# Residual and shared output kept in token rows as the accumulators' first values, ranks ahead, one comparison per tile for the one-hot rows

## The edit

The residual is transposed to token rows (`x1_row`) and stored as the first values of accumulator 0; ScalarE scales these rows by the inverse root and GpSimd multiplies by the gain, which gives the rows for the gather. The shared down product swaps its operands, so that it comes out in token rows, and is stored as the first values of accumulator 1. The tail adds the two accumulators only. The ranks are in the third shared chunk, the row transposes are spread from the first to the third. The one-hot rows of a tile are two broadcast comparisons; ScalarE multiplies the lanes by the token numbers, and four buffers replace two. The diff is cut to its core:

```diff
-                if 3 <= n < 3 + NT + 1:
-                    for a in range(2):
-                        sp.dma_start(acc_d[a][(n - 3) * P:(n - 2) * P, :], zeros[:]).then_inc(filled, 16)
...
+                if n == END + 2:
+                    sp.wait_ge(out_read, KC)
+                    sp.dma_start(gf_row[:], i["g_ffn_row"]).then_inc(wp_in, 16)
...
+                sp.dma_start(acc_d[0][n * P:(n + 1) * P, :], x1_row[:, n % X1_ROWS]).then_inc(x1_out[n % X1_ROWS], 16)
+                sp.wait_ge(rows_made, n + 1)
...
-                sp.dma_start(res_d[k], res1[:, k, :]).then_inc(res_out[min(k, 2)], 16)
+            for n in range(NT):
+                sp.wait_ge(sd_read, n + 1)
+                sp.dma_start(acc_d[1][n * P:(n + 1) * P, :], shared_row[:, n, :]).then_inc(res_out[min(n, 2)], 16)
...
-            def h2_rows(k):
-                pool.wait_ge(done, END)
-                nc.gpsimd.tensor_scalar(h2[:, k], res1[:, k], g_ffn[:, k:k + 1], None, ALU.mult).then_inc(h2_made, 1)
+            def normed_rows(n):
+                pool.wait_ge(rows_scaled, n + 1)
+                if n == 0:
+                    pool.wait_ge(wp_in, 16 * (G + 2))
+                nc.gpsimd.tensor_tensor(rows[:, n % 2], rows[:, n % 2], gf_row[:], ALU.mult).then_inc(rows_made, 1)
...
-                h2_rows(k)
             nc.gpsimd.memset(gate_rows[:], 0.0).then_inc(gates_made, 1)
+            for n in range(3):
+                normed_rows(n)
+            split_weights(pool, END + 2)
+            for n in range(3, 6):
+                normed_rows(n)
+            shared_gate(0)
+            for n in range(6, NT):
+                normed_rows(n)
+            split_weights(pool, END + 3)
+            pool.wait_ge(rows_made, NT)
             nc.gpsimd.memset(xg[0][:], 0.0).then_inc(emptied, 1)
-            split_weights(pool, END + 2)
-            shared_gate(0)
-            split_weights(pool, END + 3)
...
-                        last = nc.tensor.transpose(slots[2][:, k * P:(k + 1) * P], h2[:, k, n * P:(n + 1) * P], ident[:])
+                        last = nc.tensor.transpose(slots[2][:, k * P:(k + 1) * P], res1[:, k, n * P:(n + 1) * P], ident[:])
...
-                pe.wait_ge(numbered, n + 1)
+                pe.wait_ge(lanes_scaled, n + 1)
                 for k in range(TOP_K):
-                    last = nc.tensor.matmul(slots[3][:, 0:P], lane_id[n % 2][:, k, :], block_oh[n % 2][:, k, :],
+                    last = nc.tensor.matmul(slots[3][:, 0:P], lane_id[n % HOTS][:, k, :], block_oh[n % HOTS][:, k, :],
...
-                w = slice(n * 2 * P + f * P, n * 2 * P + (f + 1) * P)
+                x = slice(n * P, (n + 1) * P)
                 for h in range(NH):
-                    t = slice(h * HALF, (h + 1) * HALF)
-                    to = sd_slot(n)[:, t]
-                    nc.tensor.matmul(to, sdn_hi[:, w], sh_hi[:, f, t], start=(f == 0), stop=False)
-                    nc.tensor.matmul(to, sdn_hi[:, w], sh_lo[:, f, t], start=False, stop=False)
-                    last = nc.tensor.matmul(to, sdn_lo[:, w], sh_hi[:, f, t], start=False, stop=(f == 1))
+                    w = slice(f * D + h * HALF, f * D + (h + 1) * HALF)
+                    to = sd_slot(n)[:, h * HALF:(h + 1) * HALF]
+                    nc.tensor.matmul(to, sh_hi[:, f, x], sdn_hi[:, w], start=(f == 0), stop=False)
+                    nc.tensor.matmul(to, sh_lo[:, f, x], sdn_hi[:, w], start=False, stop=False)
+                    last = nc.tensor.matmul(to, sh_hi[:, f, x], sdn_lo[:, w], start=False, stop=(f == 1))
...
+                if k in (5, 7):
+                    token_rows(k // 2 - 2)
 
             def in_second_up(k):
+                if k in (0, 2, 4, 6):
+                    token_rows(2 + k // 2)
                 if k == 1:
                     inverse_to_all()
-                if k in (2, 3, 4):
-                    token_rows(2 * k - 4)
-                    token_rows(2 * k - 3)
-                if k == 5:
+                if k == 7:
+                    token_rows(6)
+
+            def in_third_up(k):
+                if k == 1:
+                    token_rows(7)
+                if k == 2:
                     ranks()
-                if k == 6:
-                    token_rows(6)
-                    token_rows(7)
...
-            def flip_residual(n):
-                pe.wait_ge(early_in[n % 2], 32 * (n // 2 + 1))
-                if n:
-                    pe.wait_ge(parted, n)
-                for k in range(KC):
-                    last = nc.tensor.transpose(slots[2][:, k * P:(k + 1) * P], res_in_t[n % 2][:, k * P:(k + 1) * P], ident[:])
-                last.then_inc(res_flipped, 1)
...
-                        if k == 2 and h == 1 and n + 2 < NT:
-                            flip_residual(n + 2)
...
-            for n in range(1, 5):
+            for n in range(1, KC - 1):
                 embed(n)
-            wait_at(pe, y_read, b + 2, g)
-            flip_residual(0)
-            embed(5)
-            embed(6)
-            flip_residual(1)
...
+                if n >= X1_ROWS:
+                    act.wait_ge(x1_out[n % X1_ROWS], 16 * (n // X1_ROWS))
                 for h in range(NH):
                     t = slice(h * HALF, (h + 1) * HALF)
                     act.wait_ge(rows_flipped, 2 * n + h + 1)
-                    nc.scalar.mul(rows[:, n % 2, t], slots[2][:, t], inv8[:, n:n + 1]).then_inc(evacuated, 1)
+                    nc.scalar.copy(x1_row[:, n % X1_ROWS, t], slots[2][:, t]).then_inc(evacuated, 1)
+                act.wait_ge(evacuated, 2 * n + 2)
+                if n >= 2:
+                    act.wait_ge(row_out[n % 2], 16 * (n // 2))
+                else:
+                    act.wait_ge(inverted, 1)
+                nc.scalar.mul(rows[:, n % 2], x1_row[:, n % X1_ROWS], inv8[:, n:n + 1]).then_inc(rows_scaled, 1)
...
-            for n in range(6):
+            for n in range(3):
+                store_rows(n)
+            act.wait_ge(router_step, INVERSE_MADE)
+            nc.scalar.copy(inv2[:], slots[3]).then_inc(inv_kept, 1)
+            for n in range(3, NT):
                 store_rows(n)
             shared_sigmoid(0)
-            for n in range(6, NT):
-                store_rows(n)
-            act.wait_ge(wp_in, 16 * (G + 2))
+            for q in range(X1_ROWS):
+                act.wait_ge(x1_out[q], 16 * (NT // X1_ROWS))
+            act.wait_ge(wp_in, 16 * (G + 3))
             nc.scalar.copy(sdn_hi[:], sdn_raw[:]).then_inc(sdn_rounded, 1)
             shared_round(0)
+
+            def scale_lanes(n):
+                act.wait_ge(numbered, n + 1)
+                nc.scalar.mul(lane_id[n % HOTS][:], lane_oh[n % HOTS][:], token[:, n:n + 1]).then_inc(lanes_scaled, 1)
+
+            for n in range(3):
+                scale_lanes(n)
...
+                if n >= HOTS:
+                    dve.wait_ge(listed, n - HOTS + 1)
                 else:
-                    dve.wait_ge(row_out[0], 16 * (NT // 2))
-                    dve.wait_ge(row_out[1], 16 * (NT // 2))
-                for k in range(TOP_K):
-                    at_k = slice(n * TOP_K + k, n * TOP_K + k + 1)
-                    last = v.tensor_scalar(lane_id[n % 2][:, k, :], ramp[:, 1:P + 1], lane_of[:, at_k], token[:, n:n + 1],
-                                           ALU.is_equal, ALU.mult)
-                last.then_inc(numbered, 1)
-                for k in range(TOP_K):
-                    at_k = slice(n * TOP_K + k, n * TOP_K + k + 1)
-                    last = v.tensor_scalar(block_oh[n % 2][:, k, :], ramp[:, 0:P], block_of[:, at_k], None, ALU.is_equal)
-                last.then_inc(blocked, 1)
-                if n == 1:
+                    dve.wait_ge(rows_flipped, 2 * NT)
+                mine = slice(n * TOP_K, (n + 1) * TOP_K)
+                over_columns = lambda a: a[:, mine].unsqueeze(2).to_broadcast([P, TOP_K, P])
+                v.tensor_tensor(lane_oh[n % HOTS][:], ramp[:, 1:P + 1].unsqueeze(1).to_broadcast([P, TOP_K, P]), over_columns(lane_of),
+                                ALU.is_equal).then_inc(numbered, 1)
+                v.tensor_tensor(block_oh[n % HOTS][:], ramp[:, 0:P].unsqueeze(1).to_broadcast([P, TOP_K, P]), over_columns(block_of),
+                                ALU.is_equal).then_inc(blocked, 1)
+                if n == 2:
                     shared_gate(1)
-                if n == 6:
-                    shared_product(1)
+            shared_product(1)
...
-                v.tensor_tensor(res1[:, k, :], sd_slot(k), res1[:, k, :], ALU.add).then_inc(sd_read, 1)
+                v.tensor_copy(shared_row[:, k, :], sd_slot(k)).then_inc(sd_read, 1)
...
-            def part(n):
-                dve.wait_ge(early_in[n % 2], 32 * (n // 2 + 1))
-                dve.wait_ge(res_flipped, n + 1)
-                v.tensor_tensor(acc1_t[n % 2][:], slots[2], acc1_t[n % 2][:], ALU.add).then_inc(parted, 1)
-
             def make_row(n):
-                dve.wait_ge(late_in[n % 2], 16 * (n // 2 + 1))
```

(102 more changed lines are left out.)

2 lines of the change are left out of this document (removed).

## The program it belongs to

```python
x = x + mixed_branches(x) @ w_out                       # x1, the residual
h = rms_norm(x, g_ffn)
scores = sigmoid(h @ w_router)                          # 64 experts, group-limited top 8 per token
routed = sum over the 8 experts of gate * ((silu(h @ w_gate[e]) * (h @ w_up[e])) @ w_down[e])
shared = (silu(h @ w_s_gate) * (h @ w_s_up)) @ w_s_down
x = x + routed + shared
x = x + sigmoid(rms_norm(x, g_ple) @ w_ple_gate) * (p @ w_ple)
return rms_norm(x, g_final)
```

## Baseline

| | before |
|---|---|
| median of three | 1928.47 us |
| profiled execution, its span | 1920.07 us, 1918.4 us |
| TensorE busy | 1818.3 us (95%) |
| VectorE, ScalarE, GpSimd busy | 1330.8, 861.6, 858.6 us |
| GpSimd product of 128x1024 (L285), mean | 2428 ns |
| ScalarE cast of 128x1024 (L1358), mean | 1053 ns |
| routing with the shared expert, about | 707 to 834 us of the span |
| tail, about | 1776 us to the end |

### Its profile

The page is one execution under the profiler, slowest core; times in us unless marked ns, Lnnn a source line. Parts: engine busy times, 40 slices in busy tenths (PEclk is TensorE's granted clock), DMA queues, the critical chain, the costliest instruction groups (busy, mean ns, idle before and its releaser), DMA issues.

```text
span 1918.4 us, 32691 instructions
## 1 busy us (share of the span) xinstructions
PE 1818.3 (95%) x8372; PEld 1473.2 (77%) x8373; DVE 1330.8 (69%) x1552; ACT 861.6 (45%) x1044; POOL 858.6 (45%) x683
## 2 busy tenths in 40 slices
PE   5999999998899998799999999999999999999897
PEld 2788888886788766587888788887887777887786
DVE  6199999924856228968677877767676867677564
ACT  4110101023601123146666766765666756666565
POOL 3456767753556566144344433434443433434000
PEclk8999999998999999899999999999999999999999
DMA  3541111221233213389888999999989989886542
GB/s 114 181 132 54 44 55 66 101 102 61 104 132 123 91 55 116 149 286 353 225 282 250 326 294 312 289 275 326 276 252 309 308 257 305 282 262 210 185 139 81
DMA packets 114246, 372.29 MB, mean 194 GB/s; under 512 B 23968, under 2 KB 33312, under 8 KB 106016
## 3 DMA queue, kind: packets, MB, share of 16 engines
q1 hardware_dynamic: 83296, 293.88, 42.7%
q0 software_dynamic: 28608, 69.55, 16.1%
q10 hardware_dynamic: 2304, 8.39, 1.1%
HBM read 327.65 MB, written 82.10 MB: 214 GB/s over the span
## 4 chain that ended last, share of the span: by engine, by line
PE 76%; DVE 7%; DMA 5%; issue 4%; ACT 3%; POOL 2%; ACTq 1%; DVEq 0%; POOLq 0%; SPq 0%
PE bank L119 10%; PE bank L121 10%; PE bank L120 10%; PE bank L1056 7%; PE bank L1057 7%; PE bank L1061 7%; PE bank L1080 4%; PE bank L1081 4%; PE bank L1086 4%; PE bank L1045 4%; DMA xg<-h_rows,cur 2%; DMA dn_raw<-in_w_dn 2%; PE bank L1177 2%; PE bank L1179 2%; PE bank L1178 2%
## 5 line engine op out<-in xcount | busy, mean ns | idle before, releaser
L119 PE MATMUL bank<-x_hi,w_hi 128*128 128x512 f32 x832 | 331.9, 399 | 21.9 <-DVE x_lo L185 14.1
L789 POOL DMA_INDIRECT acc_rows<-y,cur x98 | 182.4, 1862 | 329.4 <-ACT y L1354 305.4
L121 PE MATMUL bank<-x_hi,w_lo 128*128 128x512 f32 x832 | 327.4, 394 | 0.0
L120 PE MATMUL bank<-x_lo,w_hi 128*128 128x512 f32 x832 | 327.4, 394 | 0.0
L1722 DVE TENSOR_TENSOR gu_lo<-gu_raw,gu_hi 128x1024 fp32r<-128x1024 f32 x260 | 306.9, 1221 | 24.2 <-ACT gu_hi L1358 23.5
L1056 PE MATMUL bank<-gu_hi,xh 128*128 128x512 f32 x776 | 311.9, 402 | 0.0
L1057 PE MATMUL bank<-gu_lo,xh 128*128 128x512 f32 x776 | 304.1, 392 | 0.0
L1061 PE MATMUL bank<-gu_hi,xl 128*128 128x512 f32 x776 | 281.6, 397 | 0.0
L1493 DVE SCALAR_TENSOR_TENSOR bank<-a_buf,c_w_dw,bank 128x1024 f32<-128x1024 f32 x232 | 276.8, 1283 | 0.0
L1358 ACT CAST gu_hi<-gu_raw 128x1024 fp32r<-128x1024 f32 x260 | 260.0, 1053 | 0.0
L119 PEld LDWEIGHTS bank<-x_hi,w_hi 128*128 128x128 f32 x832 | 158.6, 191 | 60.1 <-issue 20.2
(11 more groups left out here) (279 smaller groups left out, 2986.0 us busy)
## 6 DMA issues: line engine op xcount, KB each, us to landing
gu_raw<-in_w_gu SPq DMA_DIRECT2D x256, 512.0 KB, 5.7
dn_raw<-in_w_dn SPq DMA_DIRECT2D x64, 1024.0 KB, 8.3
w_raw<-in_w_mix SPq DMA_DIRECT2D x60, 512.0 KB, 3.4
acc_rows<-zeros SPq DMA_DIRECT2D x18, 512.0 KB, 5.6
acc_t<-acc_rows SPq DMA_DIRECT2D x16, 512.0 KB, 6.0
res<-in_x SPq DMA_DIRECT2D x8, 512.0 KB, 7.0
ga_d<-stage ACTq DMA_DIRECT2D x8, 512.0 KB, 2.6
gb_d<-stage ACTq DMA_DIRECT2D x8, 512.0 KB, 2.6
```

Source lines behind the costliest of these rows:

```text
L119: nc.tensor.matmul(o, wh[:, cols], x_hi[:, k, t], start=(i == 0), stop=False)
L120: nc.tensor.matmul(o, wh[:, cols], x_lo[:, k, t], start=False, stop=False)
L121: last = nc.tensor.matmul(o, wl[:, cols], x_hi[:, k, t], start=False, stop=(i == len(ks) - 1))
L789: nc.gpsimd.indirect_dma_start(acc_d[a], bass.IndirectOffsetOnAxis(ap=cur[3 + q][:], axis=0), y[q][:], None, bounds_check=S - 1, oob_is_er ...
```

## A guess before measuring

TensorE was taken to run nearly without gaps outside routing and tail, with one-hot rows bounding routing after the change. Routing's 16 us and the tail's 9 us made 25 us: 1903 us, range 1893 to 1913.

## Timing with the edit

The edit hardly moved the run time (-0.47%).

The changed kernel took 1918.22 us (median of five, 1915.24 to 1919.66) against 1928.47 us (five, 1927.62 to 1928.95): ratio 0.9953, 95% interval 0.9938 to 0.9967. It is faster by some 10 us, where 25 us were forecast with a range that ended at 1913 us. Timed again, on the chip of the last two experiments, it took 1918.62 us against 1925.14 us, ratio 0.9965 (0.9949 to 0.9981).

The account below looks back on a forecast made before the run.

Parts of the forecast that it names:

- TensorE's wait of 4.32 us for h2 goes and the ranks come up to 3 us sooner: Routing: transposes read res1 a chunk earlier, so TensorE's 4.32 us wait goes and ranks come up to 3 us sooner.
- A broadcast product of 1,024 columns takes 1.22 us and is not stretched, so the one-hot rows save some 20 us: Routing: one-hot rows bound the stage; broadcast comparisons take 2.44 us a tile, 19.5 us for eight, some 20 us less.
- GpSimd's eight products and ScalarE's copies give some 4 us back: Routing: added GpSimd and ScalarE work delays the last weight split and first lane tile, leaving 16 us for the stage.
- The tail gives 9 us: Tail: residual transposes (5.2 us), a 1.23 us addition and the wait for the scattered residual load go; 9 us saved.
- Dropping the zero fill gives nothing: Dropping the fill frees transfers in a stretch where TensorE was full, so it gains nothing.
- The strongest way to slower: Routing: two row buffers serialize rows, about 6 us each; chunks starve, lanes start late, 1935 us; slower given 0.04.

Follow-up runs that it names:

- the last two experiments: Changed kernel with gain product cut to 8 columns and a GpSimd fill ahead of each: 1917.42 us; changed kernel again, unaltered: 1918.62 us.
- the eight traces: Traces of before (1928.47 us), changed (1918.22 us), changed again, and five variants: product cut, ranks moved, h2 as two-tile products, one-hot rows alone, cut product with fills.

## Afterwards

### Why the prediction was wrong

**The main cause.** The change lets GpSimd multiply eight token rows by the gain, about 2.4 us each, beside VectorE's routing steps, and VectorE's steps that take two tiles from SBUF, or a tile and numbers, are held until GpSimd's operation ends: a step of 0.69 us took 2.78 us. With that product cut to 8 of 1,024 columns and nothing else altered, the kernel took 1904.4 us (ratio to before 0.9889) in place of 1918.2 to 1918.6 us (0.9953 and 0.9965), and routing, from the first shared chunk to the first eviction of the shared down product, took 89.1 us in place of 101.0 to 102.0 us. Before the change it took 96.8 us.

The size of it can be worked out from the traces: for every VectorE step of this stretch, its duration less the shortest of the same step in any of the eight traces, where that is over 0.15 us. The sum is 18.2 us before, 32.1 us after and 15.5 us with the product cut. Part by part it accounts for what was seen. Up to the choice of experts the steps were held 5.4, 12.6 and 0.6 us in these three kernels, and the choice came 26.0, 33.2 and 21.1 us after the first shared chunk began: the differences are the same within 0.1 us. From the first step on the ranks to the end of the step that gives the lanes they were held 3.0, 12.9 and 5.1 us, and that part took 13.3, 23.2 and 15.4 us.

Point by point:

- *TensorE's wait of 4.32 us for h2 goes and the ranks come up to 3 us sooner.* The wait went, the second half failed. The experts were chosen 33.2 us after the first shared chunk began in place of 26.0 us; TensorE stood 6.15 us ahead of the third shared chunk, and VectorE got the ranks at 44.2 us, where it had them at 36.5 us before. The forecast took VectorE's routing steps as fixed and asked only what TensorE waits for. The new place of the ranks, behind the start of a chunk that needs a bank read by VectorE, added to it: with the ranks put ahead of that chunk, routing took 94.6 us and the kernel 1910.3 us.
- *A broadcast product of 1,024 columns takes 1.22 us and is not stretched, so the one-hot rows save some 20 us.* The first number held (1.21 to 1.22 us where GpSimd was idle), the claim behind it failed. It was read from one instruction, which had met GpSimd multiplying by one number per partition; beside products of two tiles held comparisons took 2.6 to 4.9 us. With the one-hot rows alone in the kernel before, routing became 10.1 us shorter, half of the term, and the kernel 0.35% faster. The comparisons themselves gave what they should, 3.62 us a tile before and 2.27 us where nothing held them, 10.8 us for eight tiles. The other half was the stretching of before, 9.8 us, which was to vanish: the new comparisons were held 9.4 us.
- *GpSimd's eight products and ScalarE's copies give some 4 us back.* This is the other step that failed, and each of the two is worth some 10 us of the 20 us by which routing missed. The products and copies were priced as time on their own engines. Against the one-hot rows alone (86.7 us), the other parts in routing cost 14.3 us; with the product cut to 8 columns they cost 2.4 us (89.1 us).
- *The tail gives 9 us.* It gave 11.0 us: 5.5 us until the gate product starts (35.7 us after the last whole expert before, 30.2 us after) and 5.5 us within it, where 48 transposes of the residual no longer lie between the products. The last accumulator load still lay on the chain ahead of the first row, as thought. This term was right to 2 us.
- *Dropping the zero fill gives nothing.* The first shared chunk started at 711.7 us before and at 713.5 us after, so nothing was gained; why it came 1.8 us later is not known.
- *The strongest way to slower was a chain of scale, product and store, 6 us a row.* That chain did not form: ScalarE stood 2.0 us in all for stored rows in the changed kernel. The lanes did start late, 67.4 us after the first shared chunk began in place of 49.8 us, but through VectorE's held steps, and VectorE waits for none of those rows.

The Trainium skill's page "SBUF — State Buffer", section "Who interferes with whom", states that a VectorE instruction with two SBUF inputs contends with a GpSimd instruction that reads SBUF, not with one that only writes it, and that whoever is issued first keeps the shared ports for the whole instruction. The traces agree: under GpSimd's product a step of two tiles took 2.80 us, and under a fill, which only writes, the same step took 0.69 us. The same section says that `tensor_scalar` and casts can run in a mode that contends with GpSimd; the step by numbers that took 1.91 us under a fill agrees. By that rule, work moved to GpSimd has to be priced on VectorE too, and the forecast did not.

With a fill of 1.81 us, which only writes, put ahead of each cut product, routing took 96.9 us, so 4 to 5 us of the loss hang on the product itself and 7.8 us remain when GpSimd is busy in another way. Up to the choice of experts that kernel was 6.7 us later than the one with the product merely cut, and its VectorE steps were held 6.7 us longer, so held steps carry this part as well.

What stays open: the ranks ahead of the third chunk were not tried together with the cut product, so what their place costs once the product no longer holds VectorE is not known. The kernel before was traced once, so where that execution gained its 8.4 us on the median is not known either.

### What to carry to other kernels

Before work is moved to GpSimd, lay its operations against VectorE's timeline and ask which steps there lie on the path: a product of 2.4 us can cost VectorE over 2 us although no semaphore joins the two, and the page shows it only as longer durations, never as a wait. So compare the same step's duration in two traces, not only the waits. And read "was not stretched" from an instruction only if what ran beside it had the form that will run beside it after the change.

### What was not expected of the hardware

The hold works the other way round too, and once not in turns. With the gain's product cut to 8 columns, GpSimd's timeline has this product of 128x1024, which took 2.4 us when alone:

```profile
781.14 10.17 POOL L756 TENSOR_TENSOR gs<-gs,sgs 128x1024 f32<-128x1024 f32 x1 [7.93 <-ACT sgs L1314]
```

VectorE ran comparisons of two tiles back to back at 1.14 us from one to the next from 779.90 us on, each at its usual 1.21 us; the product ended, at 791.31 us, only after VectorE had stood 0.29 us for TensorE ahead of 789.34 us. It is the one such case in the eight traces: in the changed kernel three products under the same comparisons took 3.3 us each, so that GpSimd got its turn after one comparison and held the next. What decides between the two was not found.

Between executions the expert loop varied more than the routing did: from the first eviction of the shared down product to the end of the last whole expert it took 964.2 to 972.0 us in the eight traces, and 964.9 and 970.8 us in two of the changed kernel, whose routing repeated within 1.1 us. For a change of a few microseconds ahead of such a loop, the stretch in the trace is the sharper measure.
